# Sparse layer's close: residual restored on GpSimd, gate and norm vectors loaded after the last head, fold between two low parts

## The edit

The first `restore` of the sparse layer moves from VectorE to GpSimd, into the attention, behind the stores of keys and values. ScalarE issues the loads of gate, gain, bias, scale and shift directly behind the last head, ahead of the splits of the output weights' second half. VectorE's `fold` moves from behind the second low part of `mixer_close(2)` to ahead of the first.

```diff
@@ ScalarE
             o_high(2 * NT - 1)
+            act.wait_ge(S("x_rdy"), 2 * TILES)
+            gate_norm(2)
+            scale_shift(3)
+            sample_gate(2)
             for u in range(2, 4):
                 split("out2", u // 2, u % 2)
                 if u == 2:
                     take_few(bank[O_FEW[2][0]], FEW_OUT[2])
-            act.wait_ge(S("x_rdy"), 2 * TILES)
-            gate_norm(2)
-            sample_gate(2)
-            scale_shift(3)
@@ GpSimd, behind the issue of the key and value stores
+            def restore():
+                pool.wait_ge(S("x_in"), 64 + 16 * 2)
+                for t in range(TILES):
+                    x = X[0:rows(t), t, :]
+                    nc.gpsimd.tensor_tensor(x, x, BC[0:rows(t), 1, :], ALU.mult)
+                pool.drain()
+                for t in range(TILES):
+                    x = X[0:rows(t), t, :]
+                    nc.gpsimd.tensor_tensor(x, x, BC[0:rows(t), 2, :], ALU.add).then_inc(S("x_rdy"), 1)
...
+            restore()
             experts(1)
@@ VectorE
             def mixer_close(m):
                 T = EPT[m]
+                if m == 2:
+                    dve.wait_ge(S("kv_st"), 16 * 3 * TILES)
+                    dve.wait_ge(S("x_rdy"), 2 * TILES)
+                    fold(m, HN[1])
                 low(f"out{m}", 1, 0)
...
                 low(f"out{m}", 1, 1)
                 if m == 0:
                     low("out0", 1, 2)
-                if m == 2:
-                    dve.wait_ge(S("kv_st"), 16 * 3 * TILES)
-                fold(m, HN[1])
                 if m == 0:
+                    fold(m, HN[1])
                     low("out0", 1, 3)
...
             o_low(2 * NT - 1)
             low("out2", 0, 1)
-            dve.wait_ge(S("x_in"), 64 + 16 * 2)
-            restore(1)
             mixer_close(2)
```

## What the kernel has to compute

```python
def block(x, c, l, mixer, ...):
    mod = (jax.nn.silu(c) @ w_mod[l] + b_mod[l])[:, None, :]
    sh1, sc1, g1, sh2, sc2, g2 = jnp.split(mod, 6, axis=-1)
    y, st = mixer(x * (1 + sc1) + sh1)                       # attention, then @ w_out
    x = layer_norm(ALPHA * x + g1 * y, ln1_g[l], ln1_b[l])
    f = grouped_moe(x * (1 + sc2) + sh2, w_router, b_router, w_gate[l], w_up[l], w_down[l])
    x = layer_norm(ALPHA * x + g2 * f, ln2_g[l], ln2_b[l])
    return x, st
```

## The kernel as it stood

| | before |
|---|---|
| time, median of 3 | 1922.77 us |
| profiled execution: its own time / its span | 1927.05 us / 1925.3 us |
| busy: TensorE / VectorE / ScalarE / GpSimd | 1616.9 / 1244.7 / 873.0 / 100.9 us |
| chain that ended last, by engine | TensorE 56%, DMA 14%, VectorE 14%, ScalarE 5% |

### Profiler output for the unedited kernel

How to read it: one execution, slowest core, us unless ns; L and a number is a source line. 1 busy time by engine, 2 the same in 40 slices (tenths; PEclk the granted TensorE clock), 3 DMA queues, 4 the chain that set the end, 5 groups by cost and what they waited for, 6 DMA issues and landing times.

```text
span 1925.3 us, 22576 instructions
## 1 busy us (share of the span) xinstructions
PE 1616.9 (84%) x7597; PEld 1138.6 (59%) x7597; DVE 1244.7 (65%) x1837; ACT 873.0 (45%) x1032; POOL 100.9 (5%) x149
## 2 busy tenths in 40 slices
PE   5899999899989984999998469989789639999980
PEld 2555456664667543878776056655456538787760
DVE  2442663426544547988986653378867679888868
ACT  1232433234331234888774322332462428788741
POOL 0001100001000002000000200000000020000011
PEclk8999999999999976999999558999799669999995
DMA  8667852228333669999998621212503379999963
GB/s 312 258 226 283 314 204 98 66 88 297 118 110 103 225 210 355 367 391 394 392 391 306 245 89 47 66 45 52 164 28 101 109 264 384 391 394 392 391 228 122
DMA packets 199839, 434.11 MB, mean 225 GB/s; under 512 B 15904, under 2 KB 20016, under 8 KB 198725
## 3 DMA queue, kind: packets, MB, share of 16 engines
q1 hardware_dynamic: 174338, 339.04, 49.3%
q0 software_dynamic: 18384, 73.10, 9.9%
q10 hardware_dynamic: 7036, 20.93, 3.1%
HBM read 378.84 MB, written 66.78 MB: 231 GB/s over the span
## 4 chain that ended last, share of the span: by engine, by line
PE 56%; DMA 14%; DVE 14%; ACT 5%; DVEq 5%; issue 5%; POOL 1%; ACTq 0%; SPq 0%; POOLq 0%
PE bank L713 23%; PE bank L1183 15%; DMA RING<-in_w_gate 4%; PE bank L697 4%; DMA RING<-in_w_up 3%; ACT WH L1781 2%; DVE WL L2678 2%; PE bank L735 2%; PE bank L764 2%; DMA RING<-in_w_mod 1%; PE bank L1108 1%; DMA RING<-in_w_in_ret 1%; PE bank L704 1%; DVE RINGR L2180 1%; PE bank L1104 1%
## 5 line engine op out<-in xcount | busy, mean ns | idle before, releaser
L2678 DVE TENSOR_TENSOR WL<-RING,WH 128x2048 fp32r<-128x2048 f32 x192 | 435.9, 2289 | 64.6 <-ACT WH L1781 63.5
L713 PE MATMUL bank<-RINGR,HTH 128*128 128x512 f32 (+3 forms) x1264 | 411.6, 409 | 9.1 <-DVE RINGR L2180 9.1
L1781 ACT ACTIVATE WH<-RING 128x2048 fp32r<-128x2048 f32 x192 | 364.9, 1916 | 119.5 <-PE bank L1183 98.0
L713 PEld LDWEIGHTS bank<-RINGR,HTH 128*128 128x128 f32 (+1 forms) x1264 | 232.4, 193 | 101.4 <-issue 35.2
L713 PE MATMUL bank<-RINGR,HTL 128*128 128x512 f32 (+3 forms) x632 | 253.8, 402 | 0.0
L2180 DVE TENSOR_TENSOR RINGR<-RING,RINGR 128x2048 fp32r<-128x2048 f32 (+1 forms) x48 | 106.1, 2211 | 191.7 <-PE bank L735 139.2
L697 PE MATMUL bank<-cst,M 128*128 128x128 f32 (+2 forms) x699 | 111.9, 290 | 136.3 <-DMA M<-h_d 54.0
L1183 PE MATMUL bank<-WH,HGH 128*128 128x512 f32 x512 | 204.7, 400 | 4.6 <-DVE HGL L2687 4.6
L1183 PE MATMUL bank<-WH,HGL 128*128 128x512 f32 x512 | 201.5, 394 | 0.0
L1183 PE MATMUL bank<-WL,HGH 128*128 128x512 f32 x512 | 201.3, 393 | 0.0
L697 PEld LDWEIGHTS bank<-cst,M 128*128 128x128 f32 (+2 forms) x699 | 88.9, 155 | 183.6 <-DMA M<-h_d 55.0
(11 more groups left out here) (339 smaller groups left out, 2172.6 us busy)
## 6 DMA issues: line engine op xcount, KB each, us to landing
RING<-in_w_gate SPq DMA_DIRECT2D x64, 1024.0 KB, 11.4
RING<-in_w_up SPq DMA_DIRECT2D x64, 1024.0 KB, 11.9
RING<-in_w_down SPq DMA_DIRECT2D x64, 1024.0 KB, 11.6
RING<-in_w_mod SPq DMA_DIRECT2D x48, 1024.0 KB, 10.8
RING<-in_w_in_ret SPq DMA_DIRECT2D x24, 1024.0 KB, 5.3
RING<-in_state_ret SPq DMA_DIRECT2D x16, 1024.0 KB, 7.3
out_ret_sample<-RING POOLq DMA_DIRECT2D x16, 1024.0 KB, 6.7
h_d<-y_d POOLq DMA_DIRECT2D x8, 1536.0 KB, 8.0
```

The source lines that it names most:

```text
L713: last = pe.matmul(out, x_[:, c, :], w_[:, c, :], start=start and c == n == 0, stop=stop and c == 3 and n == 2)
L1781: act.activation(WH[:, u % SPLIT, :, :], raw(u % RAW), ACT.Copy).then_inc(S("hi_rdy"), 1)
L2678: TT(WL[:, u % SPLIT, :, :], raw(u % RAW), WH[:, u % SPLIT, :, :].bitcast(F32), ALU.subtract)\
```

## Timing with the edit

About level: a run takes 0.2% more time than it did.

The kernel became slightly slower: 1925.63 us (median of 20 runs, 1921.74 to 1930.82) against 1921.89 us before (20 runs, 19 of them 1918.25 to 1926.65), a ratio of 1.002 with a 95% interval of 1.0011 to 1.0029, that is 2.1 to 5.6 us. One execution before was in a slow state, at 2444.57 us, and does not count in the ratio.

The account below looks back on a forecast made before the run. It took VectorE to bound the sparse layer's close between 1455 and 1505 us, with TensorE setting the pace late in the changed close. 7.7 us gained less 3 us of hold-up, about 5 us, gave 1918.0 us, range 1912.5 to 1925.0.

Parts of the forecast that it names:

- 7.7 us in the close: Close of the sparse layer: the output product's second half starts about 7.7 us earlier than 1495.28.
- 3 us of hold-up in the attention: Attention, where VectorE paces: each of ten GpSimd operations holds it up by about 0.3 us, losing 3 us.
- its strongest way to a slower time: Attention: all ten GpSimd operations block VectorE, 1.4 us each, 14 us; about 1929 us; slower by over 0.3%: 0.14.
- the second half's first tile: Close: TensorE's last weight quarter starts near 1485 us and gives its first tile near 1487.6.
- GpSimd was done in time: Attention: ten GpSimd operations have from about 1363 to 1449 us, 8.6 us each, before ScalarE would wait.
- the first half's first tile: Close: loads land near 1459 us, fold and first low part end near 1470, the first half near 1480.5.
- what the two stretches gain or lose is passed on to the end: Behind the close: router, expert tables and the weight stream waiting for them move with the second half's earlier start.

## Looking back

### Why the prediction was wrong

It forecast 1918.0 us, a small gain: 7.7 us in the close less 3 us of hold-up in the attention. Measured were 1925.63 us against 1921.89.

**The main cause of the slower result is GpSimd's restore inside the attention: it holds up VectorE, which paces that stretch, and lengthens the attention from 94.0 to 103.4 us, by 9.4 us.** VectorE's busy time over the same 265 instructions rises from 67.0 to 76.4 us. With this restore alone, loads and fold left in their old places, the attention took 103.9 us and the kernel 1931.32 us against 1921.22.

The step that failed is the size of that hold-up. The prediction took about 0.3 us for each of the ten GpSimd operations; it was 0.94 us. Not every operation met another: seven VectorE operations took 0.4 to 2.0 us longer than they do without GpSimd beside them, two of them 2.30 us instead of 0.29. The prediction had the mechanism as its strongest way to a slower time, at 14 us with every operation blocking for 1.4 us, and gave it too small a chance. Two things in its own rows spoke for more: VectorE was already said to pace the attention there, and each of its steps of 2.6 us holds a scaling of 0.29 us that reads and writes SBUF. GpSimd's operations, 2.35 us each, follow one another in each pass without a gap, so a scaling nearly always meets one under way.

The Trainium skill, "SBUF — State Buffer", section "SBUF: two separate sides", says that GpSimd shares a pair of SBUF ports with VectorE operations that use two ports or have two SBUF inputs, as a lock held for the whole instruction. The trace agrees: the scaling that starts at 1362.49 us, 0.1 us after a GpSimd operation (1362.36 to 1364.71), ends 0.1 us after it; it takes 2.30 us instead of 0.29, a subtraction with both inputs in SBUF 2.68 us instead of 0.69, and there is no stretch for `MAX8` and `MATCH_REPLACE8` (0.68 us) or the operation that reads PSUM (0.29 us).

The gain of the close was right in kind and mis-sized: 4.7 us instead of 7.7. The prediction let TensorE give the second half's first tile 38.8 us after the output product's first matmul; VectorE could take it only after 41.2 us. For this the last quarter of the output weights had to start near 1485 us on the clock of the trace before; but in that trace TensorE was busy with the third quarter until 1487.2 us and then waited only 0.79 us. With the change the products run without a gap from the first to the last, 2.8 us for a tile's 12 matmuls. TensorE had 6.1 us of idle time to give in the close, and the change took 4.4 of them. A sum of TensorE's idle time over the stretch would have bounded the gain before the run.

Right were these steps: GpSimd was done in time (its last operation ends 64 us before ScalarE reaches the wait, 2.3 to 2.8 us each against the 8.6 us there was room for); VectorE takes the first half's first tile 22.4 us after the output product's first matmul instead of 26.2, no longer behind a wait for the loads (that wait, 6.27 us, now stands ahead of the fold, and behind the fold VectorE still waits 5.83 us for TensorE); and what the two stretches gain or lose is passed on to the end, since both traces take the same 419.6 us behind the close and 9.4 - 4.7 = 4.7 us lies within the measured 2.1 to 5.6 us.

That the place decides, and not the work, is shown by the change with GpSimd's restore moved some 40 us later, behind the sample group's top-k: VectorE was then stretched by 11.7 us, more than before, but 8.7 us of it fell into time in which it waited for TensorE. The attention took 97.0 us and the kernel 1918.82 us, 0.9989 of the time before (0.9979 to 0.9999). That this is near the forecast of 1918.0 us is a coincidence: it is 4.7 us gained in the close and 3.0 lost, where 7.7 and 3 had been forecast.

### What to carry to other kernels

Moving elementwise work from VectorE to GpSimd was not free for VectorE here: price it by the VectorE operations in that stretch that read SBUF twice or scale or copy from SBUF to SBUF, each of which was held up for at most one GpSimd instruction, and put it where VectorE waits for another engine. Shorter GpSimd instructions shorten a single hold-up but can meet more operations: with each GpSimd operation cut into four of 256 columns, the attention's loss fell from 9.4 to 6.7 us; with GpSimd starting some 40 us later it fell to 3.0. And the idle time of the busiest engine over a stretch is the most that reordering the others can gain there.

### What the runs showed of the hardware that was not expected

- On GpSimd an operation on 8 rows costs as much as one on 128: 2.33 against 2.35 us at 1024 columns. The Trainium skill, "GPSIMD Engine Reference", section "3.1 Elementwise — side-by-side cycle accounting", gives 4497 ns for 2048 columns; half of it, 2.25 us, is an estimate close to the 2.35 us measured.
- Between the multiplications and the additions, where only the drain stands, GpSimd idles for 5.65 us, with the change and in the three experiments. What it does there was not tried.
- A VectorE copy of 128x2 elements, 0.16 us, took 0.70 us beside GpSimd instructions of 0.73 us.
